# Expert weights in 2 MB transfers with 16 KB runs, and tokens and h stored in the matching order

**Profile.** The page is one execution under the profiler, slowest core; times in us unless marked ns, Lnnn a source line. Parts: engine busy times, 40 slices in busy tenths (PEclk is TensorE's granted clock), DMA queues, the critical chain, the costliest instruction groups (busy, mean ns, idle before and its releaser), DMA issues.

```text
span 1881.0 us, 19176 instructions
## 1 busy us (share of the span) xinstructions
PE 1759.0 (94%) x8302; PEld 866.2 (46%) x8302; DVE 278.5 (15%) x765; ACT 266.2 (14%) x517; POOL 60.2 (3%) x89
## 2 busy tenths in 40 slices
PE   8999999897998899999899899899999999899997
PEld 6664333232332776433333233256644544655553
DVE  1431000000000335110000000031214031200001
ACT  2301000000000122110000000022230110111111
POOL 3010000000000003010000000000000000000000
PEclk9999999999999899999999999999999999799999
DMA  9739999999999625999999999982424423499992
GB/s 326 265 151 380 421 421 421 422 420 421 421 421 412 247 117 158 375 421 421 421 421 421 421 420 422 415 334 90 173 96 141 172 90 131 183 413 412 412 412 119
DMA packets 125301, 599.96 MB, mean 319 GB/s; under 512 B 9440, under 2 KB 18352, under 8 KB 71952
## 3 DMA queue, kind: packets, MB, share of 16 engines
q1 hardware_dynamic: 121104, 586.30, 77.7%
q0 software_dynamic: 4096, 12.25, 2.2%
HBM read 597.46 MB, written 1.05 MB: 318 GB/s over the span
## 4 chain that ended last, share of the span: by engine, by line
PE 44%; DMA 32%; issue 20%; DVE 2%; ACT 0%; SPq 0%; POOL 0%; POOLq 0%; DVEq 0%
DMA ring<-in_w_up_dram 32%; PE psum L388 23%; PE psum L543 14%; PE psum L531 1%; PE psum L570 1%; PE psum L441 1%; PE psum L454 1%; PE psum L469 1%; PE psum L383 1%; DMA ring<-in_w_mem_k_dram 0%; PE psum L511 0%; PE psum L938 0%; PE psum L440 0%; PE psum L579 0%; SPq L1906 0%
## 5 line engine op out<-in xcount | busy, mean ns | idle before, releaser
L543 PE MATMUL psum<-ring,xT 128*64 128x512 f32 (+1 forms) x3072 | 590.7, 529 | 33.6 <-DMA ring<-in_w_up_dram 20.1
L543 PEld LDWEIGHTS psum<-ring,xT 128*64 128x64 f32 x3072 | 209.6, 137 | 363.2 <-issue 259.2
L543 PE MATMUL psum<-ring,work 128*64 128x512 f32 x1280 | 296.0, 598 | 35.1 <-DMA ring<-in_w_down_dram 33.4
L388 PE MATMUL psum<-ring,xT 128*128 128x512 f32 (+1 forms) x656 | 274.6, 576 | 5.5 <-DVE xT L1567 3.3
L543 PEld LDWEIGHTS psum<-ring,work 128*64 128x64 f32 x1280 | 86.9, 136 | 231.3 <-issue 148.0
L388 PEld LDWEIGHTS psum<-ring,xT 128*128 128x128 f32 x656 | 123.7, 191 | 143.0 <-issue 134.5
L1509 DVE TENSOR_TENSOR work<-work,psum 128x512 f32<-128x512 f32 (+1 forms) x48 | 28.7, 598 | 931.7 <-PE psum L543 931.7
L388 PE MATMUL psum<-xT,ring 128*128 128x256 f32 x544 | 122.9, 386 | 2.2 <-DVE xT L1255 1.5
L531 PEld LDWEIGHTS psum<-work,x 128*128 128x128 f32 x768 | 97.0, 202 | 36.1 <-issue 36.1
L388 PEld LDWEIGHTS psum<-xT,ring 128*128 128x128 f32 x544 | 104.0, 193 | 17.7 <-DVE xT L1255 3.0
L531 PE MATMUL psum<-work,x 128*128 128x128 f32 x768 | 105.5, 293 | 4.3 <-DVE work L1482 4.3
(11 more groups left out here) (196 smaller groups left out, 779.5 us busy)
## 6 DMA issues: line engine op xcount, KB each, us to landing
ring<-in_w_gate_dram SPq DMA_DIRECT2D x128, 1024.0 KB, 25.6
ring<-in_w_up_dram SPq DMA_DIRECT2D x128, 1024.0 KB, 24.5
ring<-in_w_down_dram SPq DMA_DIRECT2D x128, 1024.0 KB, 26.4
ring<-in_w_in_dram SPq DMA_DIRECT2D x16, 2048.0 KB, 8.7
ring<-in_w_exp_gate_dram SPq DMA_DIRECT2D x32, 1024.0 KB, 7.9
ring<-in_w_exp_up_dram SPq DMA_DIRECT2D x32, 1024.0 KB, 7.4
ring<-in_w_exp_down_dram SPq DMA_DIRECT2D x32, 1024.0 KB, 9.0
ring<-in_w_in_a_dram SPq DMA_DIRECT2D x3, 2048.0 KB, 25.3
```

The lines of the kernel that those rows point to most:

```text
L388: ins = pe.matmul(b[:, cols_at[0]:cols_at[1]], lhsT=lhsT(c), rhs=rhs(c), start=(c == 0), stop=(c == k - 1))
L543: ins = pe.matmul(to[half * CAP:(half + 1) * CAP, 0:n], lhsT=lhsT, rhs=w[:, half * n:(half + 1) * n], start=first, stop=last)
```

**Old kernel.**

- time, median of 3: 1882.02 us (1878.6 to 1883.77)
- profiled execution: time, span: 1882.72 us, 1881.0 us
- TensorE busy (matmul): 1759.0 us, 94%
- VectorE, ScalarE, GpSimd busy: 278.5, 266.2, 60.2 us
- mean granted TensorE clock: 0.983 of full speed
- DMA: 599.96 MB in 125301 packets, mean 319 GB/s

**Reference program.**

```python
def expert_block(args):
    xblk, e = args
    return (jax.nn.silu(xblk @ w_gate[e]) * (xblk @ w_up[e])) @ w_down[e]
...
x = layer_norm(ALPHA * x + att, ln1_g[layer], ln1_b[layer])
h = x.reshape(B * S, D)
expert, gate = route(h, w_router, b_router)
ffn = moe_ffn(h, expert, gate, w_gate[layer], w_up[layer], w_down[layer]).reshape(B, S, D)
x = layer_norm(ALPHA * x + ffn, ln2_g[layer], ln2_b[layer])
```

**Modification.** The ring keeps its 6 slots of 2 MB, but the expert layers no longer split them: a piece is 2 MB. A partition holds four neighbouring rows of the matrix, so the runs are 16 KB in layers 0 and 1, and 8 KB in layer 2. (The down matrix of layer 2 keeps two rows a partition and runs of 8 KB.) Only the last transfer of each layer is split into two of 1 MB with a semaphore each.

The order of rows has to be matched by x and h. VectorE now writes both so that TensorE reads neighbouring columns: the last step of the normalisation ahead of each expert layer becomes two operations of 512 columns with a strided output in place of one of 1024, and the product that makes h has a strided output. The router's weights are loaded in the same order, and the copy of x that is kept for the residual is turned back, in four operations in place of two.

```diff
-PIECE = CHUNK // 2
-RAW = 2 * RING
+PIECE = CHUNK
+RAW = RING
+ROWS = 4
...
             def slot(self, i):
-                return (2 * self.n0 + i) % RAW
+                return (self.n0 + i) % RAW
...
-                            ins = pe.matmul(to[:, c * P:(c + 1) * P], lhsT=every_other(x[:, t, :], q, j), rhs=pick[:, t, :],
+                            ins = pe.matmul(to[:, c * P:(c + 1) * P], lhsT=x[:, t, at:at + P], rhs=pick[:, t, :],
...
-                def up(matrix, to, e, q):
-                    w = piece(matrix, e, q).rearrange("p (b n) -> p b n", b=PIECE // ph.width)
+                def up(matrix, to, e, chunks):
                     per = PIECE // ph.width
+                    for c in chunks:
+                        q, b = divmod(c, per)
+                        if b == 0:
+                            piece(matrix, e, q)
...
+                        ins = in_halves(to, F, lhsT, w, c == 0, c == DC - 1)
+                        if b == per - 1:
+                            ins.then_inc(sem("used"), 1)
+
+                def down(e):
+                    for c in range(2 * F // P):
+                        q, b = divmod(c, 4)
+                        if b == 0:
+                            w = piece("down", e, q).rearrange("p (b n) -> p b n", b=4)
+                        if b == 2 and ph.at("down", e, q) == ph.pieces - 1 and not ph.more:
+                            pe.wait_ge(sem("tail"), 16 + B["tail"])
...
-                        ins = pe.transpose(y_bank[:, c * P:(c + 1) * P], every_other(h, *divmod(c, 2)), ident)
+                        ins = pe.transpose(y_bank[:, c * P:(c + 1) * P], h[:, c * P:(c + 1) * P], ident)
...
+            def by_rows(ap, j):
+
+                return ap.rearrange("p (j n) -> p n j", j=j)
+
+            def in_order(ap, j):
+                return ap.rearrange("p (n j) -> p n j", j=j)
+
+            def to_rows(dst, src, scalar, param, op1):
+
+                for half in range(2):
+                    cs = slice(half * 512, (half + 1) * 512)
+                    ins = dve.scalar_tensor_tensor(out=by_rows(dst[:, cs], ROWS), in0=in_order(src[:, cs], ROWS), scalar=scalar,
+                                                   in1=in_order(param[:, cs], ROWS), op0=ALU.mult, op1=op1)
+                    ins.then_inc(S("norm" if half else "dve_step"), 1)
+                counted["dve_step"] += 1
...
-                            dve.tensor_scalar(acc[:, c, :], x[:, c, :], ALPHA, None, ALU.mult).then_inc(S("kept"), 1)
+                            for half in range(2):
+                                cs = slice(half * 512, (half + 1) * 512)
+                                dve.tensor_scalar(in_order(acc[:, c, cs], ROWS), by_rows(x[:, c, cs], ROWS), ALPHA, None, ALU.mult).then_inc(S("kept"), 1)
...
-                    dve.tensor_tensor(h[:, 0:F], silu[:, 0:F], u_bank[:, 0:F], ALU.mult).then_inc(sem("h"), 1)
+                    j = F // P
+                    dve.tensor_tensor(by_rows(h[:, 0:F], j), in_order(silu[:, 0:F], j), in_order(u_bank[:, 0:F], j), ALU.mult).then_inc(sem("h"), 1)
...
                     if matrix == "down":
-                        src = ph.wd[e, q * 256:(q + 1) * 256, :]
+                        src, j = ph.wd[e, q * 512:(q + 1) * 512, :], ph.cols // P
                     else:
                         n = P * PIECE // ph.width
-                        src = (ph.wg if matrix == "gate" else ph.wu)[e, q * n:(q + 1) * n, :]
-                    src = src.rearrange("(b p j) n -> p b (j n)", p=P, j=2)
+                        src, j = (ph.wg if matrix == "gate" else ph.wu)[e, q * n:(q + 1) * n, :], 4
+                    src = src.rearrange("(b p j) n -> p b (j n)", p=P, j=j)
```

More of the change, by code:

```diff
@@ L98 @@
 W_AB, W_ROPE = 14336, 15360
+W_CENTERED = 4096
 W_RANK = 6912
@@ L116, in build @@
         ring = sb("ring", [P, RING, CHUNK])
-        raw = ring[:].rearrange("p r (h n) -> p (r h) n", h=2)
         x = sb("x", [P, TC, D])
@@ L271, in __init__ @@
                 self.pieces = 3 * self.nq * N_EXP
-                self.chunks = self.pieces // 2
+                self.chunks = self.pieces
                 E = N_EXP
                 self.per = dict(used=self.pieces, silu=E, h=E, t_full=E, hT=E, y=E, pick=2 * E, pickg=2 * E, gathered=E, xe=E,
-                                pick_turned=E, pickT=E, scattered=4, shift=1, piece=16 * self.pieces // RAW)
+                                pick_turned=E, pickT=E, scattered=4, shift=1, piece=16 * self.pieces // RAW, tail=16)
                 times = MORE if more else 1
@@ L505, in keep @@
             def keep(k, last):
-                pe.wait_ge(*((S("kept"), TC * (k + 1)) if k < DEPTH else (S("z_v"), 12)))
+                pe.wait_ge(*((S("kept"), 2 * TC * (k + 1)) if k < DEPTH else (S("z_v"), 12)))
                 acc = W(MOE["acc"], TC, 2, 512)
@@ L519, in experts @@
                 pick, pickg, pickT = W(MOE["pick"], TC, P), W(MOE["pickg"], TC, P), W(MOE["pickT"], TC, P)
-                F, nq = ph.cols, ph.nq
-                def every_other(src, q, j):
-                    return src[:, q * 256:(q + 1) * 256].rearrange("p (n j) -> p j n", j=2)[:, j, :]
+                F = ph.cols
+                halves = range(DC // 2), range(DC // 2, DC)
                 def gather(g, half, to):
@@ L528, in gather @@
                     for c in range(4):
-                        q, j = divmod(4 * half + c, 2)
+                        at = (4 * half + c) * P
                         for t in range(TC):
-                            ins = pe.matmul(to[:, c * P:(c + 1) * P], lhsT=every_other(x[:, t, :], q, j), rhs=pick[:, t, :],
+                            ins = pe.matmul(to[:, c * P:(c + 1) * P], lhsT=x[:, t, at:at + P], rhs=pick[:, t, :],
                                             start=(t == 0), stop=(t == TC - 1))
@@ L537, in piece @@
                     pe.wait_ge(sem("piece%d" % ph.slot(i)), plus(16 * (i // RAW + 1), B["piece"]))
-                    return raw[:, ph.slot(i), :]
+                    return ring[:, ph.slot(i), :]
                 def in_halves(to, n, lhsT, w, first, last):
@@ L544, in in_halves @@
                     return ins
-                def up(matrix, to, e, q):
-                    w = piece(matrix, e, q).rearrange("p (b n) -> p b n", b=PIECE // ph.width)
+                def up(matrix, to, e, chunks):
                     per = PIECE // ph.width
-                    for b in range(per):
-                        c = per * q + b
-                        lhsT = xe[:, e // 2 % 2, c, e % 2 * CAP:(e % 2 + 1) * CAP]
[L552 to L561, removed]
+                    for c in chunks:
+                        q, b = divmod(c, per)
+                        if b == 0:
+                            piece(matrix, e, q)
+                        w = ring[:, ph.slot(ph.at(matrix, e, q)), b * ph.width:(b + 1) * ph.width]
+                        lhsT = xe[:, e // 2 % 2, c, e % 2 * CAP:(e % 2 + 1) * CAP]
+                        ins = in_halves(to, F, lhsT, w, c == 0, c == DC - 1)
[8 more added lines that the diff above has]
+                            pe.wait_ge(sem("tail"), 16 + B["tail"])
+                        half, j = divmod(c, F // P)
+                        ins = in_halves(y_bank, 512, hT[:, j, half, :], w[:, b, :], c == 0, c == 2 * F // P - 1)
+                        if b == 3:
+                            ins.then_inc(sem("used"), 1)
                 def scatter(e):
@@ L593, in experts @@
                     gather(0, 1, y_bank)
[L594 to L597, removed]
+                    for half in range(2):
+                        pe.wait_ge(sem("xe"), plus(1 + half, B["xe"]))
+                        up("gate", g_bank, 0, halves[half])
                 for e in range(first, end):
-                    for q in range(nq // 2):
-                        up("up", u_bank, e, q)
+                    up("up", u_bank, e, halves[0])
                     if e == 1 and not ph.more:
@@ L608, in experts @@
                         gather(e // 2 + 1, e % 2, m_bank)
-                    for q in range(nq // 2, nq):
-                        up("up", u_bank, e, q)
+                    up("up", u_bank, e, halves[1])
                     if e < N_EXP - 1:
                         pe.wait_ge(sem("silu"), plus(e + 1, B["silu"]))
-                        for q in range(nq // 2):
-                            up("gate", g_bank, e + 1, q)
+                        up("gate", g_bank, e + 1, halves[0])
                     turn_h(e)
@@ L617, in experts @@
                     if e < N_EXP - 1:
-                        for q in range(nq // 2, nq):
-                            up("gate", g_bank, e + 1, q)
+                        up("gate", g_bank, e + 1, halves[1])
                     pe.wait_ge(sem("hT"), plus(e + 1, B["hT"]))
-                    for q in range(nq):
-                        down(e, q)
+                    down(e)
                 if end == N_EXP:
@@ L629, in expert_layer @@
                 for m in range(RING):
```

(59 more changed lines are left out.)

**Forecast.** DMA was taken to bound expert layers 0 and 1, some 880 us, and TensorE to set layer 2's end. Terms of -9.5, -2.5, +3.5 and +1 us were summed to about -8 us: 1874 us, range 1864 to 1885 us.

**Effect.** New time over old: 0.9979, so close to no change.

Over 20 executions of each, taken together, the kernel took 1880.88 us (1875.62 to 1884.31) after the change and 1883.98 us (1878.6 to 1889.31) before it. The ratio is 0.9979, with a 95% interval of 0.997 to 0.9989: 4 us faster, 2 to 6 (the medians differ by 3.1 us, the means by 3.9). The profiled execution after spans 1879.2 us, at a mean granted clock of 0.981 of full speed (before 1881.0 us and 0.983).

The account below looks back on a forecast made before the run.

Parts of the forecast that it names:

- VectorE's strided writes: Normalisation's last step: one 1284 ns operation becomes two of about 0.7 us, six times on the path, +1 us.
- The mechanism named first: Expert layers 0 and 1: DMA engines set the pace, and longer runs raise their rate from 421 to 425.6 GB/s.
- Rate of the longer runs: DMA-bound expert layers 0 and 1: four fewer runs an engine save 0.027 us per MB, 1.1%, -9.5 us over 880 us.
- Coarser ring: Layers 0 and 1: a slot is freed after four row blocks, so refill starts some 1.8 us later each, +3.5 us.
- a tail that stays as it is: End of a layer: the last transfer is split, so the tail was claimed not to change; no cost counted.
- Contiguous reads in layer 2: Layer 2: gather's weight load takes 141 ns, not 196, mostly hidden; 0.15 us an expert, -2.5 us for 16.
- the way to a slower kernel: Rival: 16 KB runs no faster, strided VectorE writes twice as slow (+8 us), 1890 us; slower by over 0.3%: 0.11.

**Why the gain was half of what was forecast.**

The forecast was 1874 us, some 8 us under the kernel before. Measured were 1880.88 us, 4 us under it by the ratio. The direction was right and the size was not.

**The main cause: longer runs, paid back by half in a coarser ring and by a third in the dense parts, where VectorE's strided writes make TensorE wait.** The longer runs gave 12.6 us; the coarser ring took 5.8, and the dense parts 4.4, of which 2.4 are shown to be waits for VectorE. The mechanism named first was right: in the wide expert layers the DMA engines set the pace, and runs of 16 KB in place of 8 KB raise their rate from 421 to 427 GB/s. With the runs put back to 8 KB and all else kept, the rate was 421 GB/s, the two layers took 12.6 us more and the kernel 1894.82 us. The step from 1 MB to 2 MB transfers did nothing for the rate.

1. *Rate of the longer runs, forecast 1.1% or 9.5 us.* Measured 1.4% in rate and 12.6 us, so this term was too small by 3 us. I had worked out the time of a run from 412 and 421 GB/s, but 412 came from layer 2, where TensorE set the pace; it was a loose base for the estimate. Trainium skill, "DMA: Bandwidth & Descriptors", section "Where 436 GB/s comes from", puts the limit of the path into SBUF at 435 GB/s for the 16 ports together. The trace agrees in that 427 lies under it. By that figure still longer runs could give 2% at most, an estimate that no run here tests.

2. *Coarser ring, forecast 3.5 us for a later refill, and a tail that stays as it is.* Measured 5.8 us: two kernels with the same order of x and h and the same 8 KB runs, at 421 GB/s both, differ by it in layers 0 and 1, one with 12 pieces of 1 MB in its ring and one with 6 of 2 MB. The later refill was sized right: 1.7 us in layer 1, where 0.73 MB less was moved in the first 8 us. "The tail stays as it is" was wrong. The split of a layer's last transfer helps nothing, as that is a down piece, and in layer 1 TensorE waits for no transfer at the last expert's down product. The last wait of the layer for a transfer is for the up piece of the last expert, and 3.59 us of matmuls stand behind it where 1.87 us stood before. With the first refill and that up piece moved in halves of 1 MB, the two layers took 3.1 us less and the kernel 1876.15 us.

3. *Contiguous reads in layer 2, forecast 2.5 us.* Measured 2.3 us, and the same 2.3 us with pieces of 1 MB put back (1889.07 us), so they are not from larger transfers; TensorE waited for no transfer in this stretch before either. The reading behind it was only half right. The gather's weight load did not fall from 196 to 141 ns but to 192. Its 16 matmuls still got shorter, from 2.08 to 1.98 us, and the two transpositions of h from 0.34 to 0.28 us: 0.16 us an expert.

4. *VectorE's strided writes, forecast about 0.7 us an operation and 1 us in all.* **This is the step that failed most.** The operations take 1100 ns, and the dense parts ahead of layers 1 and 2 grew by 1.9 and 2.5 us, 4.4 us in all. Of this 0.96 and 1.44 us are TensorE's longer waits for these operations; the rest is mostly clock. I had taken it that a stride is free for float32 and had named twice the time only as the way to a slower kernel. The 8 us put on that were too much, since the norm ahead of layer 0 is hidden: from the start of the dense part's matmuls at 26.29 us (28.57 after) to the first gather it took 116.92 us before and 116.91 after.

Of the 2.5 us ahead of layer 2, 1.44 are the operations themselves, from the last add to the first router matmul. Before:

```profile
1599.26 0.69 DVE L1576 TENSOR_TENSOR work<-x,psum 128x512 f32<-128x512 f32 x1 [6.18 <-PE psum L388]
1605.78 6.86 PE L388 MATMUL psum<-wr,xT 128*128 128x20 f32 x32
```

and after:

```profile
1597.35 0.69 DVE L1602 TENSOR_TENSOR work<-x,psum 128x512 f32<-128x512 f32 x1 [6.18 <-PE psum L389]
1605.31 6.86 PE L389 MATMUL psum<-wr,xT 128*128 128x20 f32 x32
```

It is 6.52 us before and 7.96 after. The gather behind it took 6.42 us and not 5.64, at a mean granted clock of 0.57 and not 0.67. Ahead of layer 1, TensorE's wait for the norm and the 32 matmuls behind it were, before:

```profile
733.84 1.06 PE L383 MATMUL psum<-con,x 128*128 128x128 f32 x8 [1.50 <-DVE x L1305]
734.74 7.07 PE L388 MATMUL psum<-work,ring 128*128 128x256 f32 x32
```

after:

```profile
733.63 1.06 PE L384 MATMUL psum<-con,x 128*128 128x128 f32 x8 [2.46 <-DVE x L1293]
734.53 8.76 PE L389 MATMUL psum<-work,ring 128*128 128x256 f32 x32
```

and with VectorE's reads strided in place of its writes (1881.15 us, no faster than after):

```profile
736.10 1.06 PE L384 MATMUL psum<-con,x 128*128 128x128 f32 x8 [2.67 <-DVE x L1299]
737.00 7.07 PE L389 MATMUL psum<-work,ring 128*128 128x256 f32 x32
```

The longer wait is in all five traced kernels with the new order (2.24 to 2.67 us). The slower matmuls are in three of them, at a mean granted clock of 0.80; in the other two it stayed at 1.00, and one of these has the longest wait of all. So the length of this wait doesn't decide the clock there, and whether the change brings on the 2.3 us more that these 32 matmuls and the two gathers took in this trace is open.

Together: -12.6 + 5.8 - 2.3 + 4.4 = -4.7 us; -3.9 us in the two traces and -4.0 us by the ratio. Of the gap 0.7 us are in the wide layers, which took that much more than before when pieces of 1 MB and runs of 8 KB were put back under the new order. The terms of the forecast, -9.5 + 3.5 - 2.5 + 1, come to -7.5. The gain of the rate was set too low by 3 us and the two costs too low by 5.7; that the one made up for half of the other was luck.

**What to carry to other kernels.**

Where the DMA engines set the pace, the length of a run in DRAM is worth looking at even beyond 8 KB, but separately from the size of a transfer: 16 KB runs gave 1.4%, larger transfers at the same run length gave nothing. A ring with fewer and larger slots costs at the two ends of every DMA-bound stretch, by the work on one slot each time; find the last wait of the stretch in the timeline and cut that piece, not the one issued last. When a layout is bought with strided operands, measure what the engine takes for such an operand and which of these operations have an engine waiting behind them.

**What the runs showed of the hardware.**

- VectorE, float32, 512 columns: a product of an SBUF and a PSUM operand took 687 ns with all operands in order, 1061 ns with a step of 128 elements in the output, and 1089 ns with a step of four elements in both inputs. With 256 columns it took 421 ns in order, 421 ns with a step of two elements in the inputs, and 608 ns with a step of 128 in the output. Trainium skill, "SBUF — State Buffer", section "Door 1: The DMA port swizzle", says that SBUF has lines of 16 bytes and that accesses run at full rate when at least two of them fall in one line. The reads agree: two float32 elements apart there are two in a line, four apart only one. It also puts the step that is free at 4 for fp32; there the rows differ (1089 and not 687 ns), and they decide. The product has one operand in PSUM, but the norm's last operation has all in SBUF: with a step of four in its inputs 512 columns took 1127 ns, while 1024 in order took 1284 ns.
- TensorE's weight loads: with 128 columns of x the load barely changed when its reads became contiguous (196 to 192 ns), while that of h went from 209 to 140 ns.
- The granted clock fell in short stretches of the dense parts that differ from trace to trace in the same code. The gather ahead of layer 1 took 5.44 us at a mean granted clock of 0.70 (before) and 3.81 us at 1.00 (with two pieces a layer in halves), so single traces differ there by more than some terms of the sum.
